# Attention weights turned on VectorE, weight sums on GpSimd, and two branches by seven products

**Profile.** How to read it: one execution, slowest core, us unless ns; L and a number is a source line. 1 busy time by engine, 2 the same in 40 slices (tenths; PEclk the granted TensorE clock), 3 DMA queues, 4 the chain that set the end, 5 groups by cost and what they waited for, 6 DMA issues and landing times.

```text
span 767.1 us, 9624 instructions
## 1 busy us (share of the span) xinstructions
PE 606.2 (79%) x4103; PEld 350.8 (46%) x4103; DVE 220.8 (29%) x439; ACT 117.1 (15%) x276; POOL 36.3 (5%) x83
## 2 busy tenths in 40 slices
PE   7999999999999999998866566566466566566655
PEld 6888864988586774654232131132132122122112
DVE  1548467893434472254110010010001001001002
ACT  2324042443022221212000000000000000000002
POOL 8400002010000000000000000000000000000001
PEclk9999999999999999999988788778769769879888
DMA  9932350003443499989999999999999999999994
GB/s 372 392 110 110 111 218 3 4 1 110 172 158 109 129 395 428 422 316 442 420 431 436 431 435 427 429 434 434 432 427 432 434 434 431 427 431 436 435 420 199
DMA packets 16241, 245.80 MB, mean 320 GB/s; under 512 B 1744, under 2 KB 1744, under 8 KB 6864
## 3 DMA queue, kind: packets, MB, share of 16 engines
q1 hardware_dynamic: 16032, 245.05, 76.4%
q10 hardware_dynamic: 144, 0.26, 0.1%
q0 software_dynamic: 32, 0.00, 0.0%
HBM read 244.26 MB, written 1.05 MB: 320 GB/s over the span
## 4 chain that ended last, share of the span: by engine, by line
PE 58%; DMA 37%; DVE 2%; issue 1%; SPq 1%; ACT 0%; DVEq 0%
DMA ring<-in_exp_w_dram 34%; PE ps L619 11%; PE ps L841 9%; PE ps L1093 9%; PE ps L866 5%; PE ps L1148 4%; PE ps L984 4%; DMA ring<-in_last_quad_w_dram 3%; PE ps L733 1%; PE ps L758 1%; PE ps L628 1%; PE ps L747 1%; PE ps L717 1%; PE ps L1122 1%; PE ps L1066 1%
## 5 line engine op out<-in xcount | busy, mean ns | idle before, releaser
L1093 PE MATMUL ps<-ring,xg 128*32 128x512 f32 x468 | 125.7, 720 | 43.7 <-DMA arena<-in_exp_w_dram 43.7
L1093 PE MATMUL ps<-late,xg 128*32 128x512 f32 x224 | 63.2, 728 | 48.6 <-DMA ring<-in_exp_w_dram 48.6
L1995 DVE TENSOR_TENSOR hid<-silu,ps 128x512 f32<-128x512 f32 x8 | 5.5, 686 | 245.6 <-PE ps L1093 209.9
L1148 PE MATMUL ps<-ring,hidT 128*32 128x512 f32 x204 | 58.5, 709 | 16.6 <-DMA arena<-in_exp_w_dram 16.6
L1093 PEld LDWEIGHTS ps<-ring,xg 128*32 128x32 f32 x468 | 29.2, 130 | 90.4 <-DMA arena<-in_exp_w_dram 48.9
L619 PE MATMUL ps<-hT,ring 128*128 128x256 f32 x320 | 69.9, 380 | 0.1
L619 PEld LDWEIGHTS ps<-hT,ring 128*128 128x128 f32 x320 | 60.6, 190 | 9.4 <-issue 0.8
L1093 PEld LDWEIGHTS ps<-late,xg 128*32 128x32 f32 x224 | 15.4, 131 | 95.0 <-issue 74.2
L1093 PE MATMUL ps<-arena,xg 128*32 128x512 f32 x192 | 55.5, 744 | 0.0
L841 PE MATMUL ps<-ring,x_sum 128*128 128x256 f32 x192 | 44.4, 379 | 0.0
L1148 PE MATMUL ps<-late,hidT 128*32 128x512 f32 x96 | 26.8, 721 | 18.2 <-DMA ring<-in_exp_w_dram 18.2
(11 more groups left out here) (365 smaller groups left out, 817.1 us busy)
## 6 DMA issues: line engine op xcount, KB each, us to landing
ring<-in_exp_w_dram SPq DMA_DIRECT2D x18, 4096.0 KB, 22.7
ring<-in_trunk_dram SPq DMA_DIRECT2D x18, 2048.0 KB, 8.4
late<-in_exp_w_dram SPq DMA_DIRECT2D x9, 4096.0 KB, 19.7
arena<-in_exp_w_dram SPq DMA_DIRECT2D x8, 4096.0 KB, 29.2
ring<-in_exp_w_dram SPq DMA_DIRECT2D x5, 2048.0 KB, 21.9
arena<-in_exp_w_dram SPq DMA_DIRECT2D x3, 2048.0 KB, 11.9
arena<-in_exp_w_dram SPq DMA_DIRECT2D x8, 512.0 KB, 11.2
late<-in_exp_w_dram SPq DMA_DIRECT2D x8, 512.0 KB, 12.0
```

The costliest lines, as they stand in the source:

```text
L1093: mm = pe.matmul(ps[strip(e), 4 + g, :], xg[b][:, k, strip(e)], w, start=(k == 0), stop=(k == KD - 1))
L1148: mm = pe.matmul(ps[strip(e), 5 + n, :], hidT[:, k, strip(e)], w, start=(k == 0), stop=(k == HC - 1))
```

**Old kernel.**

| what | value |
|---|---|
| median of three runs | 769.46 us |
| the profiled execution, its own time | 768.82 us |
| its span in the trace | 767.1 us |
| PE busy, whole span | 606.2 us (79%) |
| DVE, ACT, GpSimd (POOL) busy | 220.8, 117.1, 36.3 us |
| 160 to 200 us: PE, DVE, ACT, POOL busy | 40.00, 25.80, 11.44, 0.00 us of 40 |
| 200 to 240 us: the same | 40.00, 13.78, 7.64, 0.00 us of 40 |
| 280 to 320 us: moved by DMA | 420 GB/s |
| 320 to 345 us: moved by DMA | 340 GB/s |
| 430 to 600 us: PE busy, moved by DMA | 102.80 us of 170, 432 GB/s |

**Computes.**

```python
# attention: p is the softmax of the scores, o = p @ v for each of 8 heads of 64
p = jax.nn.softmax(jnp.concatenate([s_sel, s_own], axis=-1), axis=-1)
o = (jnp.einsum('bhqjl,bhqjld->bhqd', p_sel, v_sel)
     + jnp.einsum('bhql,bhld->bhqd', p[..., MOBA_TOPK * L:], v_own))
...
# three branches (A attention, B RWKV-7, C pooling), gated and merged
gates = jax.nn.sigmoid(z[..., GATE_OFF:GATE_OFF + GATE_COLS].astype(jnp.float32))
gates = gates.reshape(B, S, N_BRANCH, D)
ys = jnp.stack([y_attn.astype(x.dtype), y_rwkv.astype(x.dtype), y_pool.astype(x.dtype)], axis=2)
proj = jnp.einsum('bsiw,iwd->bsid', ys, w_branch[l])
merged = jnp.sum(gates * proj, axis=2).astype(x.dtype)
x = x + merged @ w_out[l]
h2 = rmsnorm(x, norm2_g[l])
x = x + hier_moe(h2, ...)   # 32 SwiGLU experts, top 2 of one group of 8
```

**Change tried.** TensorE's transposes of the attention weights (`pT`) go. DVE transposes them instead, in 16 instructions of 32 partitions by 24 blocks of 32x32, eight before and eight after `combine("gC0")`, and the products with the values come behind branch C. GpSimd makes the sums of weights of all pieces (the last sum of a branch piece stays with DVE). Branches C and A are cut in quarters too, seven products of two 512-column matmuls each in place of eight, and ACT moves the partial results. The products of a gate run in a new order, and its bank b now takes two of them. `gates`, `merged`, `prob`, `x_sum` and `kt` change place. In the transfer queue, the second load of x comes right behind piece gB1's load, and two small expert loads come behind the piece wo1.

```diff
--- before.py
+++ after.py
...
-    plan += [(f"pt{h}", 0) for h in range(6)] + [("o0", 1), ("pt6", 0), ("pt7", 0), ("o1", 1)]
     plan += [("X0", 1), ("gC0b", 0), ("gC0d", 0), ("gC0a", 0), ("SA0", 1), ("pw", 1), ("pw1", 1), ("gC1b", 0), ("gC1d", 0), ("gC1a", 0), ("St", 1)]
-    plan += [(f"pC{n}", 0) for n in range(4)]
+    plan += [(f"pC{bank}", 0) for bank in "bcda"] + [("o0", 1), ("o1", 1)]
     plan += [("X1e", 1), ("X1o", 1), ("gA0b", 0), ("gA0d", 0), ("gA0a", 0), ("SA1", 1), ("gA1b", 0), ("gA1d", 0), ("gA1a", 0)]
     plan += [("Y0", 1), ("Y1e", 1), ("Y1o", 1)]
-    plan += [(f"pA{n}", 0) for n in range(4)]
+    plan += [(f"pA{bank}", 0) for bank in "bcda"]
...
-        prob = flat_gm[:, 0:H * 384].rearrange("p (h k) -> p h k", h=H)
-        probT = [flat_gm[:, 3072:3456], flat_gm[:, 3456:3840], blk(8)[:, 0:384], blk(8)[:, 384:768]]
...
+        prob = flat_gm[:, 1024:1024 + H * 384].rearrange("p (h k) -> p h k", h=H)
+        prob_tiles = flat_gm[:, 1024:1024 + H * 384].rearrange("p (n k) -> p n k", k=P)
+        probT = sb("probT", [P, 3 * H, P], over="qk")
...
-        gates, merged = [gm[:, n].rearrange("p k t -> p (k t)").rearrange("p (t d) -> p t d", t=TT) for n in (1, 0)]
-        mergedT = gates
-        x_sum = sb("x_sum", [P, 4, 4, P], over="qk")
+        gates = gm[:, 0].rearrange("p k t -> p (k t)").rearrange("p (h t d) -> p h t d", h=2, t=TT)
+        merged = gm[:, 1].rearrange("p k t -> p (k t)").rearrange("p (t d) -> p t d", t=TT)
+        mergedT = merged
         sums = ring[:, 3 * PIECE:4 * PIECE]
-        w_diff3, w_sum2, w_diff4 = (sums[:, n * 1024:(n + 1) * 1024].rearrange("p (k c) -> p k c", k=4) for n in range(3))
-        part1, part7, part16, part165 = (sums[:, 3072 + n * 256:3072 + (n + 1) * 256] for n in range(4))
+        w_sum2, w_diff3 = (sums[:, n * 1024:(n + 1) * 1024] for n in range(2))
+        part1, part7, part16, part165 = (sums[:, 2048 + n * 256:2048 + (n + 1) * 256] for n in range(4))
+        wide_parts = (sums[:, 2048:2560], sums[:, 2560:3072], bkn[:, 0, :], bkn[:, 1, :])
+        y_sum = {"C": blk(8).rearrange("p (n k t) -> p n k t", n=4, k=2),
+                 "A": va[:].rearrange("p t d -> p (t d)").rearrange("p (n k t) -> p n k t", n=4, k=2)}
+        x_sum_places = (sums[:, 3072:3584], sums[:, 3584:4096], level_mask[:].rearrange("p l x t -> p (l x t)")[:, 0:512],
+                        causal[:].rearrange("p m t -> p (m t)"))
+        x_sum = [place.rearrange("p (k t) -> p k t", k=4) for place in x_sum_places]
...
+            def weight_sums(name):
+
+                n = SEVEN.index(name)
+                w11, w12, _, w22 = quarters(name)
+                m = PIECES.index(name)
+                g.wait_ge(loaded[slot_of(m)], trunk_loads(m))
+                if n:
+                    g.wait_ge(s["w_sum_ok"], 3 * n)
+                nc.gpsimd.tensor_tensor(w12, w12, w11, ALU.subtract).then_inc(s["w_sum_ok"], 1)
+                g.wait_ge(s["w_sum_ok"], 3 * n + 1)
+                if n:
+                    g.wait_ge(s["part_full"], 3 * n)
+                    g.wait_ge(s["w_last_ok"], n)
+                nc.gpsimd.tensor_tensor(like(w_sum2, w22), w22, w12, ALU.subtract).then_inc(s["w_sum_ok"], 1)
+                g.wait_ge(s["w_sum_ok"], 3 * n + 2)
+                nc.gpsimd.tensor_tensor(like(w_diff3, w22), like(w_sum2, w22), w11, ALU.subtract).then_inc(s["w_sum_ok"], 1)
+                g.wait_ge(s["w_sum_ok"], 3 * n + 3)
+
+            def last_weight_sum(name):
+
+                n = SEVEN.index(name)
+                w21 = quarters(name)[2]
+                g.wait_ge(s["part_full"], 3 * n + 1)
+                nc.gpsimd.tensor_tensor(w21, w21, like(w_sum2, w21), ALU.subtract).then_inc(s["w_last_ok"], 1)
+                g.wait_ge(s["w_last_ok"], n + 1)
...
             g.wait_ge(s["prob_ok"], 4)
+            wait_full(g, "av1")
+            weight_sums("gC0")
             wait_drained(g, "T32_0", "T32_1", "T32_2", "T32_3", "at4", "at5")
             g.wait_ge(s["turned"], 24)
             for half in range(2):
                 rows = slice(64 * half, 64 * half + 64)
                 nc.gpsimd.tensor_copy(invT[rows, :, rows], triT[rows, :, :]).then_inc(s["diag_ok"], 1)
             g.wait_ge(s["diag_ok"], 2)
+            last_weight_sum("gC0")
+            for name in SEVEN[1:]:
+                weight_sums(name)
+                if name[0] == "g":
+                    last_weight_sum(name)
...
-            def pT(h):
-                b = open_fill(f"pt{h}")
-                need("prob_ok", 2 if h < 4 else 4)
-                for j in range(3):
-                    mm = pe.transpose(b[:, j * P:(j + 1) * P], prob[:, h, j * P:(j + 1) * P], ident[:])
-                close_fill(f"pt{h}", mm)
...
             def gate_half(br, half):
 
 
-                n = 2 * "CAB".index(br) + half
-                w = need_piece(f"g{br}{half}")
+                n = SEVEN.index(f"g{br}{half}")
+                need_piece(f"g{br}{half}")
+                w11, w12, w21, w22 = quarters(f"g{br}{half}")
                 first, second = slice(0, P), slice(P, T)
-                a, d = open_fill(f"g{br}{half}a"), open_fill(f"g{br}{half}d")
 
                 def product(b, rows, weights, start, stop):
                     for k in range(4):
@@ -842,21 +857,53 @@
                                        stop=stop and k == 3, skip_group_check=True)
                     return mm
 
-                product(a, hT[:, 0:4, first], w[:, 0:4, 0:256], True, False).then_inc(s["part_full"], 1)
+                b = open_fill(f"g{br}{half}b")
+                product(b[:, 0:256], hT[:, 4:8, first], w21, True, False)
+                a = open_fill(f"g{br}{half}a")
+                product(a, hT[:, 0:4, first], w11, True, False).then_inc(s["part_full"], 1)
                 need("x_sum_ok", 4)
...
+                close_fill(f"g{br}{half}b", product(b[:, 256:512], x_sum[3], w22, False, True))
+                need("w_sum_ok", 3 * n + 3)
+                d = open_fill(f"g{br}{half}d")
+                product(d, x_sum[2], like(w_diff3, w22), True, False).then_inc(s["part_full"], 1)
+                need("part_ok", 3 * n + 1)
+                product(a, x_sum[1], like(w_sum2, w22), False, False).then_inc(s["part_full"], 1)
+                need("w_last_ok", n + 1)
+                need("part_ok", 3 * n + 2)
+                close_fill(f"g{br}{half}d", product(d, hT[:, 4:8, second], w21, False, True))
+                need("part_ok", 3 * n + 3)
+                close_fill(f"g{br}{half}a", product(a, x_sum[0], w12, False, True))
+
+            def branch_by_seven(br, y):
+
+                n = SEVEN.index(f"p{br}")
+                need_piece(f"p{br}")
+                w11, w12, w21, w22 = quarters(f"p{br}")
+                y11, y12, _, y22 = (y[:, k:k + 2, t:t + P] for t in (0, P) for k in (0, 2))
+
+                def product(b, rows, weights, start, stop):
+                    for k in range(2):
+                        mm = pe.matmul(b, rows[:, k, :], weights[:, k, :], start=start and k == 0, stop=stop and k == 1,
+                                       skip_group_check=True)
+                    return mm
+
+                a = open_fill(f"p{br}a")
+                product(a, y11, w11, True, False).then_inc(s["part_full"], 1)
+                need("y_sum_ok", 4 * "CA".index(br) + 4)
+                need("w_sum_ok", 3 * n + 3)
+                d = open_fill(f"p{br}d")
+                product(d, y_sum[br][:, 2], like(w_diff3, w22), True, False).then_inc(s["part_full"], 1)
+                b = open_fill(f"p{br}b")
+                close_fill(f"p{br}b", product(b, y12, w21, True, True))
+                need("part_ok", 3 * n + 1)
+                product(a, y_sum[br][:, 1], like(w_sum2, w22), False, False).then_inc(s["part_full"], 1)
+                c = open_fill(f"p{br}c")
+                close_fill(f"p{br}c", product(c, y_sum[br][:, 3], w22, True, True))
+                need("w_last_ok", n + 1)
+                need("part_ok", 3 * n + 2)
+                close_fill(f"p{br}d", product(d, y22, w21, False, True))
+                need("part_ok", 3 * n + 3)
+                close_fill(f"p{br}a", product(a, y_sum[br][:, 0], w12, False, True))
 
...
-            branch("C", y_pool)
+            branch_by_seven("C", y_pool)
+
+            def attention_values(n):
+
+                b = open_fill(f"o{n}")
+                for i in range(2):
+                    h = 4 * n + 2 * i
+                    both = [(slice(64 * x, 64 * x + 64), slice((h + x) * DH, (h + x + 1) * DH), 3 * (h + x)) for x in range(2)]
+                    for rows, head, tile in both:
+                        pe.matmul(b[rows, i * T:i * T + P], va[:, 0, head], probT[:, tile, :], start=True, stop=True)
+                    for j in range(2):
+                        for rows, head, tile in both:
+                            mm = pe.matmul(b[rows, i * T + P:(i + 1) * T], va[:, j, head], probT[:, tile + 1 + j, :],
```

(190 more changed lines are left out.)

58 lines of the change are left out of this document (2 added, 56 removed).

**After the run.** Run time went up by 1.9%.

The changed kernel took 784.4 us, the median of four runs (782.9 to 785.16); the kernel before took 769.61 us beside it. The ratio is 1.019, with a 95% interval of 1.0172 to 1.0207. The profiled execution took 783.89 us, with a span of 782.2 us against 767.1.

A forecast was written before the change was run, and what follows sets the result against it. The prediction took PE's own program, from about 155 to 304 us, as the bound. Work saved, waits and GpSimd beside DVE summed to -6.5 + 5 + 3 = +1.5 us: 770.8 us, between 765 and 776 in 8 of 10 cases.

The forecast's parts named there:

- PE's program, busy without a gap: From about 155 to 304 us PE never idles, so its own program is the path there.
- a shift of it passes to the end: PE frees the slots that start the experts' transfers, so its shift reaches the end nearly one for one.
- PE loses about 6.5 us of work: PE drops 24 transposes, about 3.1 us, and work in two branches, about 3.5 us; together 6.5 us could be won.
- PE would wait twice for them: In gate C1, PE waits 1.6 us for bank d and 3.4 us for ACT's move, 5 us in all.
- A transpose of 768 columns: On DVE, one was estimated at 0.86 us, eight at 6.9 us.
- the term for GpSimd working beside DVE: GpSimd working beside DVE's pool groups adds 2 to 4 us, all on the same chain.
- the term of 3 us: The value entered in the sum for GpSimd working beside DVE's pool groups, estimated at 2 to 4 us.
- the term of 5: PE's two waits in gate C1 behind DVE's transposes, 1.6 and 3.4 us, entered in the sum as 5 us.

**Why the prediction was wrong.**

The main cause of the measured outcome is that GpSimd's sums of weights stop DVE. The kernel became 14.8 us slower (784.4 against 769.6 us). Each kernel named here ran beside the kernel before, and its time is given against that. With only GpSimd's sums cut to an eighth of their columns, so that seven eighths of that work was left out, the kernel was 1.9 us slower (772.4 against 770.4 us): 12.9 us came back. With nothing left out and GpSimd's sums only held until DVE's pool groups (the short operations that make the pooling branch's input) were done, it was 7.5 us slower (777.9 against 770.4): 7.3 us came back by moving them alone. The second cause is DVE's transposes of the attention weights: with these cut to one block of 24 and the sums whole, 9.8 us came back (775.4 against 770.4).

- The forecast held that PE's program, busy without a gap from 155 to 304 us, bounds the kernel there, and that a shift of it passes to the end. Right: branch B began 15.9 us later and the span grew by 15.1.
- It held that PE loses about 6.5 us of work: the identity transposes, 3.1, and an eighth of two branches, 3.5. Right in size: PE's timeline has X0 5.8 us earlier, the value products 2.8 us long in their new place, and the two branches 1.6 and 1.7 us shorter, 6.3 in all; and with both GpSimd's sums and DVE's transposes cut to a small part, the kernel took 762.8 us, 7.2 under the kernel before.
- It held that DVE's transposes come between the pool groups and what gate C1 needs, and that PE would wait twice for them, 1.6 and 3.4 us. The places were right, but 5 us was too little. A transpose of 768 columns was put at 0.86 us; eight took 8.0 us, 1.0 each, so the two rounds took 2.2 us more than estimated. With GpSimd's sums cut the two waits measured 2.95 and 4.16 us, and the products behind the second took 2.9 us longer at a lowered clock; with the transposes cut as well, 9.1 us more went (from 1.9 above the kernel before to 7.2 under it).
- The step that failed is the term for GpSimd working beside DVE: 2 to 4 us, "all of it on the same chain". It was taken from one sum of x that took 1.52 us while GpSimd copied, and read as a moderate slowing. It is a standstill until GpSimd's instruction ends. In the kernel before GpSimd's copies took about 1.3 us each, so the standstill was short; the sums of weights take 2.35 us. The pool groups are short dependent operations, and four of them, of 4 to 255 columns, took 2.3 to 2.6 us each. The groups took 17.2 us in place of 8.8, which alone is 8.4 us, and PE idled 5.3 us before the pooling products, a wait that the forecast did not have.
- It put the contention in one place. There was a second: in branch A's merge (DVE multiplies the branch by its gate and adds it up) three operations of 512 columns took 2.7 us each and one 2.1, in place of 0.69. Gate B0 had to wait for the merge twice: PE idled 2.3 us until the merge had read the PSUM bank that gate B0 fills next, and ACT moved the gate's first part only after the merge's last operation. Gate B0 took 16.2 us in place of 12.1. With the sums cut it took 12.1 again; with the sums only held in the pool groups it stayed at 16.2.
- It had no term for the clock. Before, the granted clock was 1.00 throughout the trunk; after the idle time of 5.3 us it was 0.65 of full speed from 177 to 185.8 us, a mean over stretches at 1.2 and at 2.4 GHz. Most of that was hidden behind DVE; what was not lay behind the wait of 2.5 us in gate C1: with PE's idle times filled by repeated products, the two products behind that wait took 1.7 us less.
- It had no wait before branch B either. One of 1.3 us was there, and 1.1 us of it stayed with both the sums and the transposes cut, so these two do not make it; its cause was not tested.

The sum as forecast was -6.5 + 5 + 3 = +1.5, that is 770.8 us, and the range ended at 776. By the kernels with parts cut, each against the kernel before beside it, it is -7.2 (both cut), + 9.1 (the transposes put back whole), + 12.9 (the sums put back whole), 14.8 in all: the term of 3 us was short by 10, the term of 5 by 4. The term of 3 alone would have brought the time out of the range.

The Trainium skill, "SBUF — State Buffer", section "Who interferes with whom", states that the pair of ports that DVE shares with GpSimd is an exclusive lock, that a DVE instruction with two SBUF inputs contends with a GpSimd instruction that reads SBUF, that the order of issue decides which of the two blocks, and that a DVE instruction with at most one SBUF input does not contend outside the 2-port performance modes. By that rule each short pool operation may pay one whole GpSimd sum. The trace agrees: 2.30 us for 4 columns beside a sum of 2.35 us, and 8.0 us for eight transposes, which have one input, with or without GpSimd's sums among them. One copy of 2 columns, which has one input too, was held until a GpSimd sum ended (0.42 us in place of 0.16); whether it ran in such a mode no row shows.

**What to carry to other kernels.**

Work moved to GpSimd is not free for DVE: before moving it, list the DVE operations with two inputs in SBUF that will run beside it, and price each that can meet a GpSimd instruction at the length of that instruction, not at a share of its own. If such a row of short operations decides when TensorE goes on, hold the GpSimd work until the row is done; here that one wait gave 7.3 us back. And when work is taken off TensorE ahead of a point where it meets another engine, follow that engine's row of work to the point, since it does not move forward with TensorE.

**What the runs showed of the hardware.**

The kind and place of the operands decide whether DVE is stopped. Beside GpSimd's sums of 2.35 us, operations with two inputs in SBUF that met a sum near its start took 2.2 to 2.75 us, whatever their width from 4 to 512 columns. Operations of 256 and 512 columns with one input in PSUM and one in SBUF took 0.42 and 0.68 us beside such a sum, as they did alone, and eight 768-column transposes took 8.0 us as they did alone. A small copy with one input in SBUF was held: 0.42 us in place of 0.16 for 2 columns, ending with a GpSimd sum. It works the other way too: GpSimd sums that began while such an operation of DVE's was still running took up to 2.68 us.

A GpSimd sum of two SBUF inputs of 1024 columns took 2.35 us; DVE took 1.23 us for the same sum.

TensorE's clock fell with its idle time. The products behind 5.3 us of idling took 3.75 us in place of 1.95, and with the idle time filled by repeated products the granted clock from 170 to 203 us was 1.00. The lower level is 1.2 GHz and the full one 2.4 GHz. The Trainium skill, "TensorE: Matmul & The Clock Gate", section "What's actually happening", says that an array which has been idle is clocked at 1.2 GHz; the trace agrees, with a granted clock of 0.65 behind the 5.3 us of idling and of 1.00 where they were filled.
